# Inverse square roots in nine small VectorE steps in place of eleven, in a hybrid decoder layer on eight cores

## The chip, the cores and the metric

The kernel runs on the 8 cores of one Trainium2 chip (cores 0 to 3 are one die, 4 to 7 the other). Each core computes 64 of the 512 tokens and writes its own part of the output; the cores exchange nothing. The metric is the device time in microseconds (us) of the slowest core.

## The reference

One layer of a hybrid decoder, x of shape (1, 512, 1024), float32:

```python
h = x + hybrid_mixer(rmsnorm(x, norm1_g), ...)
h = h + conv_glu_ffn(rmsnorm(h, norm2_g), w_up, conv_ffn, w_down)
out = rmsnorm(h, norm_f)

def rmsnorm(x, g): return x * rsqrt(mean(x * x) + EPS) * g
def l2norm(x):     return x * rsqrt(sum(x * x) + EPS)
```

The mixer has three branches: a gated delta rule (4 heads of 128, its q and k normalised by l2norm, its output by rmsnorm), a gated short convolution, and attention with forget gates. The branches are gated, added and multiplied by w_o. The second half is an up projection to 2 x 2816 channels, a convolution over three tokens, a gate, and a down projection.

So an inverse square root is needed at six places: the rms of the input, the norms of k, the norms of q, the rms of the delta rule's output, the rms of the residual, and the rms of the final output.

## The kernel before, in words

The program writes the instruction streams of the engines by hand (one block for each engine in `build`), with semaphores between them. Each engine works strictly in its own order.

Weights stream from HBM in pieces of 1 MB into a ring of six, later eight buffers (SP, `fetch`, L402). A buffer is fetched again when its last reader is through: up to the output projection that is VectorE's split of a piece, then the branch matmuls, then the up projection's (`up_mm`), then the down projection's (`dn_mm`). For the first projections each weight is split in two parts for TensorE: ScalarE casts the high part (L974), VectorE subtracts to get the low part (`lo_first` L1338, `lo_second` L1345), and TensorE does three matmuls for each product (L454 to L456 for units, L484 to L486 for token-major groups).

VectorE computes every inverse square root itself, by `rsqrt(y, x, a, done)` at L1352: two integer instructions make a first guess from the bits of the number (L1353, L1354), and three steps of Newton follow, three instructions each (L1356, L1357, L1358). Every instruction except an end with a signal of its own goes through `link`, which adds to a semaphore and waits for it, so that the next one starts only when this one has ended. The tiles are tiny: 1 to 16 elements in each partition.

The six calls, with what stands around each:

1. L1379, tile `col`, after the column sums of squares (TensorE L521, `rstat_mm`). The result goes to `diag` (L1381), which TensorE turns into a row (`norm_row`, L527); VectorE copies that row to `rms_row` (L1384), scales the first unit with it (L1396) and makes the low part for which TensorE's third unit waits (L1338).
2. L1456, tile `nrm`, in `key_norms`, after unit 5. Two GpSimd instructions (L1264, which build rows from columns released by L1454) run beside it. Behind it on VectorE stand the scaling of the next unit (L1396), the low parts, the taps, and after two more units `v_rows(0)` with `kb` (L1476), for which TensorE's `kk` waits (L624).
3. L1575, tile `qst`, in `v_rq`, placed in the second chunk behind TensorE's `q_sums`. Behind it on VectorE stands a level of the triangular inverse (L1544, L1546), for which TensorE's L654 waits.
4. L1697, tile `ost`, after the squares of the delta rule's output (ScalarE L1181). Behind it stand two multiplications (L1699, L1701) and the first `gate_branch` (L1688), which frees the accumulator bank that TensorE's third branch product (L508) is to fill.
5. L1733, tile `rfac`, done signal `rf_ok`, in the up projection, after TensorE's `residual_sums` (L910). Its reader is ScalarE's `u_copy` (L1206), which also waits for both halves of the first pair of groups (`up_mm`).
6. L1797, tile `ffac`, done signal `ff_ok`, after the last matmuls (L958), the squares (ScalarE L1220) and their sum (TensorE L963). Its reader is the last VectorE work (L1802), and then the output is stored (L430).

Of the kernel before, what the change touches and what calls it, by code (L numbers as in the profile page):

```python
# [20 lines left out]
ALU = mybir.AluOpType  # L21
# [23 lines left out]
NLEV = 7  # L45
NEG = -1.0e30
GRP = 512
NARROW = 3 * H
KD = 4
WARM = 4  # L50
RING = 6
HALF_GRP = KT * GRP // 2

# [5 lines left out]
G_UP = 21  # L59
N_UP = 2 * FF // GRP  # L60
PAIRS = (N_UP + 1) // 2
# [51 lines left out]
def xt_at(h):  # L113
    return 2 * (1 - h % 2) + h // 2
FOLD_NARROW = slice(P - NARROW, P)

# [66 lines left out]
def build(nc, xT, xres_d, consts, masks_d, amask_d, params, w_small, gf_d, wstream, out):  # L183
    ctx = ExitStack()
    with ctx:
        def sb(name, shape, dt=F32, scope=ctx):
            return scope.enter_context(nc.sbuf_tensor(name, shape, dt))

        def overlay(*groups):
# [14 lines left out]
            [("kv", [P, 2 * H, T])],  # L204
            [("gf", [P, GRP]), ("xres", [P, D]), ("res", [P, D]), ("mgT_h", [P, KT, ROWS], F32R), ("mgT_l", [P, KT, ROWS], F32R)])
        ring = [sb(f"ring{s}", [P, HALF_GRP]) for s in range(RING)]
        cst = sb("cst", [P, NCONST, P])
        amask = sb("amask", [P, T])
        prm = sb("prm", [P, NPRM])
        ws = sb("ws", [P, KT, NARROW])  # L210
        ws2 = sb("ws2", [P, KT, 2 * NARROW], F32R)

# [18 lines left out]
            [("fk", [P, H, T]), ("fvt", [P, H, NT, P])],  # L231
            [("mg", [P, D]), ("mg2", [P, GRP]), ("u_own0", [P, GRP]), ("u_own1", [P, GRP]), ("u_halo0", [P, GRP // 2]), ("u_halo1", [P, GRP // 2])])
        u_own, u_halo = (u_own0, u_own1), (u_halo0, u_halo1)
# [44 lines left out]
        gn_half = sb("gn_half", [P, 1])  # L278
        fin = xres[:, 0:GRP]
        rst = sb("rst", [P, 8])  # L280
# [99 lines left out]
        def _(sp):  # L380
            def fetch(q):
                old = BEFORE[q]
                if q in MORE and BUFFER[q] == RING:
                    sp.wait_ge(sig["rows_mm"], NT)
                elif q in MORE:
                    complete(sp, A_GATE + 5)
                elif old is None:
                    pass
                elif G_BR <= old // 2 < G_O:
                    complete(sp, A_BR + old - 2 * G_BR)  # L390
                elif old // 2 >= G_DN:
                    sp.wait_ge(sig["dn_mm"], old - 2 * G_DN + 1)
                elif old // 2 >= G_UP:
                    u = old - 2 * G_UP
                    sp.wait_ge(sig["up_mm"], 2 * (u // 4) + (u % 4 // 2 if u // 4 < PAIRS - 1 else u % 4) + 1)
                else:
                    for p, (q_p, _) in enumerate(PIECES):
                        if q_p == old:
                            split_ready(sp, p, 0)
                            split_ready(sp, p, 1)  # L400
                c = q % 2 * HALF_GRP
                sp.dma_start(ring[BUFFER[q]][:, :], wstream[q // 2, :, c:c + HALF_GRP]).then_inc(ring_in[BUFFER[q]], 16)  # L402
# [10 lines left out]
            fetch(1)  # L413
            sp.dma_start(ws[:, :, :], w_small.rearrange("p (k c) -> p k c", c=NARROW)).then_inc(sig["ws_in"], 16)
            for q in range(2, HALVES):
# [10 lines left out]
            for n in range(2):  # L426
                sp.wait_ge(sig["out_ok"], n + 1)
                for hf in range(2):
                    c = slice(n * GRP // 2, (n + 1) * GRP // 2)
                    sp.dma_start(out[:, hf * GRP + n * GRP // 2:hf * GRP + (n + 1) * GRP // 2], fin[hf * OWN:(hf + 1) * OWN, c])\  # L430
# [21 lines left out]
        def _(pe):  # L452
# [83 lines left out]
            def narrow_columns():  # L536

                pe.wait_ge(sig["ws2_ok"], 1)
                for k in range(KT):
                    pe.matmul(fb[2][0:2 * NARROW, :], ws2[:, k, :], xg_h[:, k, :], start=k == 0, stop=False)  # L540
                    mm = pe.matmul(fb[2][0:2 * NARROW, :], ws2[:, k, :], xg_l[:, k, :], start=False, stop=k == KT - 1)
                mm.then_inc(sig["nar_mm"], 1)
# [782 lines left out]
        def _(dve):  # L1325
            links = [0]

            def link(ins):

                links[0] += 1  # L1330
                ins.then_inc(sig["v_chain"], 1)
                dve.wait_ge(sig["v_chain"], links[0])
# [19 lines left out]
            def rsqrt(y, x, a, done=None):  # L1352
                link(dve.tensor_scalar(a.bitcast(I32), x.bitcast(I32), 1, None, ALU.arith_shift_right))  # L1353
                link(dve.tensor_scalar(y.bitcast(I32), a.bitcast(I32), -1.0, float(0x5F3759DF), ALU.mult, ALU.add))  # L1354
                for n in range(3):
                    link(dve.tensor_tensor(a, y, y, ALU.mult))  # L1356
                    link(dve.scalar_tensor_tensor(out=a, in0=a, scalar=-0.5, in1=x, op0=ALU.mult, op1=ALU.mult))  # L1357
                    end = dve.scalar_tensor_tensor(out=y, in0=a, scalar=1.5, in1=y, op0=ALU.add, op1=ALU.mult)  # L1358
                    if n == 2 and done is not None:
                        end.then_inc(done, 1)  # L1360
                    else:
                        link(end)

            dve.wait_ge(sig["prm_in"], 16)
            dve.tensor_scalar(gn_half[:, :], prm[:, PRM["gdn_norm"]], 0.5, None, ALU.mult)
            for k in range(KT):
                dve.wait_ge(sig["xgh_ok"], k + 1)
                dve.scalar_tensor_tensor(out=xg_l[:, k, :], in0=x_in[:, k, :], scalar=prm_col("g1", k),
                                         in1=xg_h[:, k, :].bitcast(F32), op0=ALU.mult, op1=ALU.subtract).then_inc(sig["xgl_ok"], 1)
# [7 lines left out]
            dve.wait_ge(sig["rstat_mm"], 1)  # L1377
            link(dve.tensor_scalar(col[:, 0, :], fb[0][:, 0:NT], 1.0 / D, EPS, ALU.mult, ALU.add))
            rsqrt(col[:, 1, :], col[:, 0, :], col[:, 2, :])  # L1379
            dve.wait_ge(sig["cst_in"], 16)  # L1380
            dve.tensor_tensor(diag[:, :, :], tiles(ident, NT), heads(col[:, 1, :]), ALU.mult).then_inc(sig["diag_ok"], 1)  # L1381
# [66 lines left out]
            def key_norms():  # L1448

                dve.wait_ge(sig["stat_mm"], H)  # L1450
                rev = fb[1][:, 0:16].rearrange("p (n t i) -> p n t i", n=2, t=NT)
                dve.tensor_copy(bet[:, 2, :, 1::2], rev[:, 0])
                dve.tensor_copy(bet[:, 1, :, 0::2], g16[:, :, 0::2])
                dve.tensor_copy(bet[:, 1, :, 1::2], rev[:, 1]).then_inc(sig["brk_ok"], 1)  # L1454
                link(dve.tensor_scalar(nrm[:, 0, :], fb[0][:, 0:NT * H], 4.0 * EPS, None, ALU.add))
                rsqrt(nrm[:, 1, :], nrm[:, 0, :], nrm[:, 2, :])  # L1456
                rk = nrm[:, 1, :].rearrange("p (t h) -> p t h", h=H)
                link(dve.tensor_copy(gcols[:, :, Q_RK, :], rk))
                dve.tensor_tensor(gcols[:, :, Q_BRK, :], bet[:, 2, :, :], rk, ALU.mult).then_inc(sig["brk_ok"], 1)
                dve.wait_ge(sig["brk_ok"], 2)  # L1460
                link(dve.tensor_scalar(gcols[:, :, Q_HB, :], bet[:, 2, :, :], 0.5, None, ALU.mult))
# [109 lines left out]
            def v_rq(c):  # L1571

                dve.wait_ge(sig["qss_mm"], 1)
                link(dve.tensor_scalar(qst[:, 0, :], fb[2][:, 0:H], 4.0 * EPS, None, ALU.add))
                rsqrt(qst[:, 1, :], qst[:, 0, :], qst[:, 2, :])  # L1575
                dve.tensor_scalar(qst[:, 1, :], qst[:, 1, :], HD ** -0.5, None, ALU.mult).then_inc(sig["rq_ok"], 1)
# [129 lines left out]
            for n in range(2):  # L1706
                gate_branch(2, n)
                if n:
# [3 lines left out]
                                         in1=mgT_h[:, 4 * n:4 * n + 4, :].bitcast(F32), op0=ALU.mult, op1=ALU.subtract)\  # L1712
# [87 lines left out]
            for n in range(2):  # L1800
                c = slice(n * GRP // 2, (n + 1) * GRP // 2)
                dve.scalar_tensor_tensor(out=fin[:, c], in0=fb[2][:, c], scalar=ffac[:, 2:3], in1=gf[:, c],  # L1802
                                         op0=ALU.mult, op1=ALU.mult).then_inc(sig["out_ok"], 1)
# [119 lines left out]
```

## Time and profile before

| What | us |
|---|---|
| Median of 3 runs | 415.4 (413.47 to 418.44) |
| The profiled execution's own time | 415.76 |
| Span of its slowest core (core 4) | 414.0 |
| Spans of the eight cores | 409.3 to 414.0 |
| Busy in core 4: TensorE, VectorE, ScalarE, GpSimd | 384.5, 269.8, 161.6, 65.2 |

The profile's page and its rows are of core 4, the slowest, unless a row is said to be of another core. The span runs from the first to the last instruction of that core; 1.8 us of the execution's own time lie around it.

### The profile page before, as it was taken

The numbers are of one execution on the slowest core, as the hardware profiler recorded it, in microseconds if no ns is written. First come the engines' busy times: TensorE is split into PE (matmuls) and PEld (weight loads), VectorE is DVE, ScalarE is ACT, GpSimd is POOL, SyncE is SP. The second block draws the span as 40 slices with busy tenths as digits, with TensorE's granted clock in tenths as the row PEclk, the third lists the DMA queues.
The fourth block names the chain that finished last, engine by engine and source line by source line (L and its number), as shares of the span: only waits on it lengthen the run. The fifth ranks groups of instructions, "written<-read, shape, count | busy, mean of one in ns | idle before, by whom it ended". The sixth has DMA issues, their size and how long they took to land.

```text
span 414.0 us, 6332 instructions; the slowest of 8 cores (409.3 to 414.0 us)
## 1 busy us (share of the span) xinstructions
PE 384.5 (93%) x2388; PEld 265.6 (64%) x2388; DVE 269.8 (65%) x591; ACT 161.6 (39%) x332; POOL 65.2 (16%) x68
## 2 busy tenths in 40 slices
PE   6898999979999999999799889999999999999982
PEld 2665888768888888777587777785444444446320
DVE  2955899888468677898967978856565234434202
ACT  3711646233262445766657536751243110111000
POOL 2420011315502150043800213000000000000000
PEclk9598999989999999999989969999999999999997
DMA  7993522022053113656445763655999899999981
GB/s 197 316 340 140 184 103 85 18 101 71 32 183 123 30 74 103 211 197 203 173 148 199 295 196 108 217 192 184 296 358 348 301 322 325 339 345 341 341 315 25
DMA packets 13323, 83.61 MB, mean 202 GB/s; under 512 B 1579, under 2 KB 1963, under 8 KB 3821
## 3 DMA queue, kind: packets, MB, share of 16 engines
q1 hardware_dynamic: 13293, 83.21, 59.5%
q8 instruction: 19, 0.31, 0.3%
q14 instruction: 11, 0.09, 0.1%
HBM read 82.94 MB, written 0.26 MB: 201 GB/s over the span
## 4 chain that ended last, share of the span: by engine, by line
PE 64%; DVE 24%; DMA 5%; ACT 3%; issue 2%; SPq 0%; DVEq 0%; ACTq 0%
PE acc L936 10%; PE acc L508 5%; PE gb L940 5%; DVE w_l L1338 4%; PE acc L454 4%; DVE w_l L1345 4%; PE acc L456 4%; PE acc L484 4%; PE acc L455 4%; PE acc L485 4%; PE acc L486 4%; DMA ring<-wstream_in 3%; PE gb L654 3%; PE gb L671 2%; DMA x_in<-xT_in 2%
## 5 line engine op out<-in xcount | busy, mean ns | idle before, releaser
L974 ACT CAST w_h<-ring 128x512 fp32r<-128x512 f32 x144 | 86.8, 619 | 85.4 <-PE acc L456 39.5
L1338 DVE TENSOR_TENSOR w_l<-ring,w_h 128x512 fp32r<-128x512 f32 x72 | 54.1, 751 | 18.7 <-ACT w_h L974 18.2
L1345 DVE TENSOR_TENSOR w_l<-ring,w_h 128x512 fp32r<-128x512 f32 x72 | 54.2, 753 | 12.2 <-ACT w_h L974 12.1
L454 PE MATMUL acc<-xg_h,w_h 128*128 128x512 f32 x112 | 47.6, 425 | 2.1 <-DVE w_l L1338 2.1
L484 PE MATMUL acc<-w_h,xw_h 128*128 128x512 f32 x96 | 44.5, 463 | 4.4 <-DVE w_l L1338 4.4
L936 PE MATMUL acc<-ring,r 128*32 128x512 f32 (+1 forms) x384 | 46.9, 560 | 0.0
L1294 POOL TENSOR_TENSOR olev<-lt,msk 128x256 f32<-128x256 f32 x24 | 24.5, 1027 | 131.2 <-DVE lt L1499 80.2
L456 PE MATMUL acc<-xg_h,w_l 128*128 128x512 f32 x112 | 44.7, 399 | 0.0
L455 PE MATMUL acc<-xg_l,w_h 128*128 128x512 f32 x112 | 44.5, 397 | 0.0
L485 PE MATMUL acc<-w_l,xw_h 128*128 128x512 f32 x96 | 39.3, 409 | 0.0
L486 PE MATMUL acc<-w_h,xw_l 128*128 128x512 f32 x96 | 38.9, 405 | 0.0
L940 PEld LDWEIGHTS gb<-ring,r 128*32 128x32 f32 x384 | 12.5, 110 | 25.3 <-issue 23.9
L1742 DVE TENSOR_TENSOR yc<-fb,prm 128x256 f32<-128x256 f32 x11 | 4.7, 425 | 36.0 <-PE fb L902 35.9
L940 PE MATMUL gb<-ring,r 128*32 128x256 f32 (+1 forms) x384 | 27.8, 361 | 0.0
L454 PEld LDWEIGHTS acc<-xg_h,w_h 128*128 128x128 f32 x112 | 21.5, 192 | 6.5 <-DVE w_l L1338 2.9
L484 PEld LDWEIGHTS acc<-w_h,xw_h 128*128 128x128 f32 x96 | 19.0, 198 | 9.6 <-DVE w_l L1338 5.8
L456 PEld LDWEIGHTS acc<-xg_h,w_l 128*128 128x128 f32 x112 | 21.4, 191 | 5.0
L455 PEld LDWEIGHTS acc<-xg_l,w_h 128*128 128x128 f32 x112 | 21.6, 193 | 3.5
L486 PEld LDWEIGHTS acc<-w_h,xw_l 128*128 128x128 f32 x96 | 18.7, 195 | 4.7
L958 PE MATMUL fb<-ring,hT 128*64 128x512 f32 x88 | 19.9, 597 | 1.4 <-DMA ring<-wstream_in 1.4
L485 PEld LDWEIGHTS acc<-w_l,xw_h 128*128 128x128 f32 x96 | 18.9, 197 | 3.3 <-issue 1.0
L654 PEld LDWEIGHTS gb<-xi,olev 128*128 128x128 f32 x96 | 14.3, 196 | 7.3 <-issue 5.8
(295 smaller groups left out, 648.1 us busy)
## 6 DMA issues: line engine op xcount, KB each, us to landing
ring<-wstream_in SPq DMA_DIRECT2D x74, 1024.0 KB, 8.7
x_in<-xT_in SPq DMA_DIRECT2D x4, 512.0 KB, 8.8
ring<-wstream_in SPq DMA_DIRECT2D x2, 512.0 KB, 9.2
msk<-masks_in SPq DMA_DIRECT2D x1, 832.0 KB, 9.5
cst<-consts_in SPq DMA_DIRECT2D x1, 384.0 KB, 12.4
xres<-xres_in SPq DMA_DIRECT2D x1, 264.0 KB
amask<-amask_in SPq DMA_DIRECT2D x1, 256.0 KB, 22.7
gf<-gf_in SPq DMA_DIRECT2D x1, 256.0 KB, 10.7
```

The costliest lines, as they stand in the source:

```text
L454: pe.matmul(o, wh, xh, start=start, stop=False)
L455: pe.matmul(o, wh, xl, start=False, stop=False)
L456: return pe.matmul(o, wl, xh, start=False, stop=stop)
L484: pe.matmul(o, xh[:, k, :], h, start=k == 0, stop=False)
L485: pe.matmul(o, xh[:, k, :], l, start=False, stop=False)
L486: pe.matmul(o, xl[:, k, :], h, start=False, stop=k == KT - 1).then_inc(sig["w_used"], 1)
L654: mm = pe.matmul(gb[0][:, P * i:P * i + P], olev[lev % 2][:, i, :], interleaved(xi, lev, i), start=True, stop=True)
L936: pe.matmul(own[HALF * j:HALF * (j + 1), 0:n], r32[:, k, t:t + HALF], w[j // 2], start=k == 0, stop=k == KT - 1)
L940: mm = pe.matmul(halo[HALF * j:HALF * (j + 1), 0:n // 2], r32[:, k, 0:HALF], w[j // 2][:, c:c + n // 2], start=k == 0, stop=k == KT - 1)
L974: act.copy(w_h[place(p)][:, piece_half(hf)], piece_raw(p, hf)).then_inc(sig["hi_ok"], 1)
L1338: dve.tensor_tensor(w_l[place(p)][:, c], piece_raw(p, 0), w_h[place(p)][:, c].bitcast(F32), ALU.subtract)\
L1345: dve.tensor_tensor(w_l[place(p)][:, c], piece_raw(p, 1), w_h[place(p)][:, c].bitcast(F32), ALU.subtract)\
```

## The change

`rsqrt` keeps its two integer instructions and its last three (with other constants). The first two steps of Newton, six instructions, become one step of third order with four instructions. All six places call the same function, so each has nine instructions in place of eleven. Nothing moves, and no wait on another engine is added or removed.

```diff
+CUBIC = (0.3751396041, -3.3358129386, 5.0014890059)
...
             def rsqrt(y, x, a, done=None):
                 link(dve.tensor_scalar(a.bitcast(I32), x.bitcast(I32), 1, None, ALU.arith_shift_right))
                 link(dve.tensor_scalar(y.bitcast(I32), a.bitcast(I32), -1.0, float(0x5F3759DF), ALU.mult, ALU.add))
-                for n in range(3):
-                    link(dve.tensor_tensor(a, y, y, ALU.mult))
-                    link(dve.scalar_tensor_tensor(out=a, in0=a, scalar=-0.5, in1=x, op0=ALU.mult, op1=ALU.mult))
-                    end = dve.scalar_tensor_tensor(out=y, in0=a, scalar=1.5, in1=y, op0=ALU.add, op1=ALU.mult)
-                    if n == 2 and done is not None:
-                        end.then_inc(done, 1)
-                    else:
-                        link(end)
+                link(dve.tensor_tensor(a, y, y, ALU.mult))
+                link(dve.tensor_tensor(a, a, x, ALU.mult))
+                link(dve.scalar_tensor_tensor(out=a, in0=a, scalar=CUBIC[1], in1=a, op0=ALU.add, op1=ALU.mult))
+                link(dve.scalar_tensor_tensor(out=y, in0=a, scalar=CUBIC[2], in1=y, op0=ALU.add, op1=ALU.mult))
+                link(dve.tensor_tensor(a, y, y, ALU.mult))
+                link(dve.scalar_tensor_tensor(out=a, in0=a, scalar=-0.5 * CUBIC[0] ** 3, in1=x, op0=ALU.mult, op1=ALU.mult))
+                end = dve.scalar_tensor_tensor(out=y, in0=a, scalar=1.5 * CUBIC[0], in1=y, op0=ALU.add, op1=ALU.mult)
+                if done is not None:
+                    end.then_inc(done, 1)
+                else:
+                    link(end)
```

## Rows read from the trace of the kernel before

**Rows 1.** The page's chain that ended last, shares of the span by engine.

```profile
PE 64%; DVE 24%; DMA 5%; ACT 3%; issue 2%; SPq 0%; DVEq 0%; ACTq 0%
```

**Rows 2.** Spans and granted clock by core: the slowest core.

```profile
core 4: 414.0 us, clock 0.961
```

**Rows 3.** Timeline at place 1. Columns: start, us, engine, line, what [idle before <-releaser].

```profile
28.23 0.16 DVE L1358 SCALAR_TENSOR_TENSOR col<-col 128x4 f32<-128x4 f32 x1
28.29 0.39 PE L455 MATMUL gb<-xg_l,w_h 128*128 128x512 f32 x1
28.43 0.69 DVE L1381 TENSOR_TENSOR diag<-cst,col 128x512 f32<-128x512 f32 x1
28.51 0.39 PE L456 MATMUL gb<-xg_h,w_l 128*128 128x512 f32 x1
...
29.17 1.12 PE L527 MATMUL fb<-diag,cst 128*128 128x512 f32 x2 [0.27 <-DVE diag L1381]
...
32.41 0.50 PE L454 MATMUL acc<-xg_h,w_h 128*128 128x512 f32 x1 [2.11 <-DVE w_l L1338]
```

**Rows 4.** Timeline at place 2 and where its queue ends.

```profile
70.85 1.04 POOL L1264 TENSOR_TENSOR row_hi<-msk,gch 128x512 fp32r<-128x512 f32 x1
70.87 1.06 DVE L1357 SCALAR_TENSOR_TENSOR nrm<-nrm 128x16 f32<-128x16 f32 x1
...
73.17 0.18 DVE L1357 SCALAR_TENSOR_TENSOR nrm<-nrm 128x16 f32<-128x16 f32 x1
...
73.38 0.18 DVE L1358 SCALAR_TENSOR_TENSOR nrm<-nrm 128x16 f32<-128x16 f32 x1
...
74.84 0.69 DVE L1396 TENSOR_TENSOR yq<-acc,rms_row 128x512 f32<-128x512 f32 x1
...
85.27 2.08 PE L624 MATMUL gb<-kb,kv 128*128 128x128 f32 x8 [2.20 <-DVE kb L1476]
```

**Rows 5.** Timeline at place 3.

```profile
158.58 0.41 DVE L1544 TENSOR_TENSOR xi<-xi,gb 128x256 f32<-128x256 f32 x1
...
159.17 0.65 PE L654 MATMUL gb<-xi,olev 128*128 128x128 f32 x4
```

**Rows 6.** Timeline at place 4, from three windows (a group cut by a window's end).

```profile
281.45 7.03 PE L508 MATMUL acc<-ring,scT 128*128 128x512 f32 x16
...
287.71 0.68 DVE L1688 SCALAR_TENSOR_TENSOR mg<-tg,acc 128x512 f32<-128x512 f32 x1
287.89 0.59 PE L508 MATMUL acc<-ring,scT 128*128 128x512 f32 x1
...
288.49 0.67 PE L508 MATMUL acc<-ring,fxT 128*128 128x512 f32 x1
```

**Rows 7.** Timeline at place 5.

```profile
327.83 0.16 DVE L1358 SCALAR_TENSOR_TENSOR rfac<-rfac 128x2 f32<-128x2 f32 x1
...
328.42 0.69 ACT L1206 ACTIVATE u_own<-acc,rfac 128x512 f32<-128x512 f32 x1 [7.39 <-PE gb L940]
```

**Rows 8.** Timeline at place 6.

```profile
408.94 0.16 DVE L1358 SCALAR_TENSOR_TENSOR ffac<-ffac 128x1 f32<-128x1 f32 x1
409.13 0.88 DVE L1802 SCALAR_TENSOR_TENSOR xres<-fb,ffac,gf 128x256 f32<-128x256 f32 x2
```

**Rows 9.** Windows: PE, PEld, DVE, ACT, POOL busy (x), clock, DMA share, GB/s.

```profile
322.00:326.00 4.00, 4.00 (x52) 1.76 (x48) 0.30 (x2) 0.00 (x0) 0.00 (x0) 1.00 0.71 229
340.00:380.00 40.00, 40.00 (x504) 18.80 (x493) 15.39 (x48) 6.11 (x15) 0.00 (x0) 1.00 1.00 336
```

**Rows 10.** Chain in order of time: the last stretch that is a transfer's.

```profile
389.87 13.76 DMA ring<-wstream_in
```

**Rows 11.** Place 2's matmuls in core 0.

```profile
84.79 1.16 PE L624 MATMUL gb<-kb,kv 128*128 128x128 f32 x8 [2.19 <-DVE kb L1476]
```

**Rows 12.** The first instruction of place 4: core 4, then core 0.

```profile
283.73 0.17 DVE L1696 TENSOR_SCALAR ost<-ost 128x4 f32<-128x4 f32 x1 [1.34 <-ACT o_b L1181]
...
279.75 0.17 DVE L1696 TENSOR_SCALAR ost<-ost 128x4 f32<-128x4 f32 x1 [1.35 <-ACT o_b L1181]
```

## The prediction

> **What bounds the kernel now.** I read the spans of the cores first, then the page's chain, then the chain in order of time, and then the timeline around each of the six calls. The chain is 64% TensorE and 24% VectorE, with 5% of transfers [rows 1]. So neither engine is the bound throughout. A saved VectorE step is worth something only at a place where TensorE, or the end, waits for what VectorE does behind it. Reading by share (VectorE busy for 65% of the span) would tell nothing here: the question is what waits behind each of the six calls.
>
> The last third is another matter. From 340 to 380 the DMA share is 1.00 at 336 GB/s, and the last long piece of the chain is a transfer of 13.76 us that starts at 389.87 [rows 9, 10]. There the matmuls no longer set the pace; the weights do. But the stream had room at 322 to 326: its share was 0.71, at 229 GB/s [rows 9]. A fetch is issued when a matmul or a split has released a buffer. A stream with gaps was waiting for such releases. So a gain made before about 326 moves the releases and with them the start of the gapless stretch, and reaches the end. A gain inside the gapless stretch would be lost. One made after the last transfer counts in full.
>
> **What one removed step is worth.** The steps are tied by semaphores, so start to start counts, not the 0.16 us that one is busy. With 4 elements a step starts 0.20 after the one before (28.23 to 28.43), with 16 elements 0.21 (73.17 to 73.38), with one 0.19 (408.94 to 409.13) [rows 3, 4, 8]. Two steps fewer are 0.39 to 0.42 at a place. The change also turns one scalar-tensor-tensor instruction into a tensor-tensor instruction. In this case the other tensor-tensor steps of the function start at the same pitch in the same timelines; I cost that at nothing. All six calls together save 12 steps and some 2.4 us of VectorE time. That is not the gain.
>
> A rule to weigh here: the Trainium skill, page "VectorE: DVE Perf Modes", section "The TRN2 errata", lists for VectorE from SBUF to SBUF 58 cycles plus one for each element at 0.96 GHz, an estimated 65 ns for 4 elements; by that the sum below would be near 0.6 us. The same section has (N+151)/0.96 ns for a float32 tensor-tensor instruction, which is 161 ns, and the row at 28.23 shows 0.16. The row decides against the first figure.
>
> **Place by place.**
>
> Place 1 (`col`). TensorE's L527 waits for `diag`. Its matmuls before start 0.22 apart (28.29, 28.51), so it would be free at 28.73 and starts at 29.17: 0.44 of waiting by starts, 0.27 by the profile's own modelled ends [rows 3]. Two steps fewer bring `diag` 0.39 earlier. That fits in by starts, and by the other reading only 0.27 does. I take 0.39, because the matmuls in the rows before do follow each other at 0.22. What follows (the row, its copy, the scaled unit, the low part, then L454 at 32.41 after 2.11 idle [rows 3]) is one chain with nothing beside it.
>
> Place 2 (`nrm`). Behind the call VectorE's queue goes on with L1396, and at its end stands `kb`, for which TensorE's L624 waits 2.20 us [rows 4]. A removed step counts: 0.42. One thing could spoil it. Two of the old steps (70.87 and the next) took about 1 us rather than 0.18, each ending with a GpSimd instruction of 1.04 us beside it [rows 4]. Removing steps does not remove this: the fourth step still starts at 70.87, and the two blocked ones are merely other steps. If a tensor-tensor step were not blocked there, the fourth would end 0.9 earlier but the fifth would be caught and then the sixth, so 0.2 more would be gained; if the new order met one more GpSimd instruction, up to 1.0 would be lost. GpSimd's next pair is released by the result itself and shifts with it, so I take 0.42.
>
> Place 3 (`qst`). The next VectorE instruction, `xi`, is behind this call and would start up to 0.39 earlier. It starts at 158.58 and is done at 158.99, and its reader L654 starts at 159.17 without a recorded wait for VectorE, behind other matmuls [rows 5]. TensorE's own queue is the cover. Zero. Without that cover it would be 0.39.
>
> Place 4 (`ost`). Behind the call VectorE releases the bank at 288.39 (287.71 plus 0.68), and the first matmul into it starts at 288.49. The sixteen before it start 0.43 apart, the last at 287.89, so TensorE would be free at 288.32 [rows 6]. The wait is not recorded as one, since a modelled end covers it, but 0.17 is lost. With the bank freed at 288.00 all of that 0.17 returns and TensorE is then late itself, so the other 0.22 is hidden. Bounds 0 and 0.39.
>
> Place 5 (`rfac`). The result is ready at 327.99; its reader starts at 328.42, released by TensorE's L940 [rows 7]. Zero; the cover is 0.4 us of matmuls.
>
> Place 6 (`ffac`). After the last matmul there is nothing but this chain and the output [rows 8]. 0.39, with nothing to hide it.
>
> **Sum.** 0.39 + 0.42 + 0 + 0.17 + 0 + 0.39 = 1.37 us. The profiled execution took 415.76, of which the sum makes 414.4. That execution stood 0.36 above the median of the runs, 415.4; from the median it is 414.0, and I forecast that.
>
> **Rivals.**
>
> *The stream eats it.* If the transfers were the bound from 284 on, the 0.98 of places 1, 2 and 4 would be given back as a longer wait for the last pieces, and only place 6 would stay: 415.4 - 0.39 = 415.0. For it: share 1.00 from 340 on and the 13.76 of transfer in the chain. Against it: the share of 0.71 at 322 to 326, which is over 1 us of room in 4 us [rows 9, 10].
>
> *One half-speed stretch fewer.* TensorE waits 2.20 us at L624 in core 4, and its eight matmuls then take 2.08; in core 0, after a wait of 2.19, the same take 1.16 [rows 4, 11]. So core 4, the slowest, had its clock at the lower level of 1.2 GHz there and lost 0.92. With place 2 shortened this wait is some 1.8. If the clock then stays up in all cores, the slowest gains 0.9 more: 413.1. For it: the wait really shrinks. Against it: core 0 shows that as long a wait need not cost anything, and another core may be the slowest next.
>
> *A longer half-speed stretch, slower than before.* From L624 to place 4 core 4 took 198.46 us and core 0 194.96 [rows 4, 11, 12]: 3.50 more, 0.92 of it L624, the other 2.6 in later stretches at the lower level (core 4's mean granted clock is 0.961 [rows 2]). The change moves all work of the middle by 0.8 us against whatever sets the clock. If the slowest core gets one more such stretch than in the runs before, the time is 414.0 + 2.6 = 416.6. It decides as soon as the additional loss exceeds the 1.37 gained. For it: the runs before already spread from 413.47 to 418.44. Against it: nothing in the change makes TensorE wait longer anywhere.
>
> *Fewer places count.* If places 1 and 4 go by the less favourable reading, the sum is 1.1 and not 1.37: 414.3. That lies within the forecast.
>
> **How the numbers follow.** The forecast with its small variants has 0.58; the stream 0.12; one stretch fewer 0.16; one more 0.14. One per cent, about what a measurement of this kernel can tell from no change, is 4.2 us. The largest gain that the terms allow is 1.37 plus 0.2 and 0.2 (places 2 and 4 at their upper bounds) plus 0.9, or 2.7; so faster by over 1% needs luck of the runs, and gets 0.05; slower by over 1% needs more than two long stretches, 0.03; no difference that can be told, 0.92. The median of a few runs may itself lie 1 to 2 us off by these stretches, so the range goes from 411.9 to 416.7: below, the case with one stretch fewer and 1.2 for the runs; above, the case with one more.
>
> **What would show it.** In the profile after: nine steps at each place at the old pitch; L1381's successor on TensorE with a wait near 0 in place of 0.27; two steps of about 1 us still among the nine of place 2, and the wait at L624 near 1.8; the same distance from place 3 to its L654, with TensorE unchanged; the matmul after the sixteen of L508 following at 0.43; ScalarE's first copy of the up projection still released by TensorE; the last transfer ending as much earlier as the up projection started; and VectorE's part of the tail 0.39 shorter. The forecast is wrong if the start of the up projection comes 1 us earlier and the last transfer does not, or if place 2 is not shorter by 0.4.

## The result and the profile after

The changed kernel takes 413.47 us (median of 22 runs, 411.48 to 414.78), the kernel before 414.79 in as many. One run of the kernel before, at 428.89, fell in a slower state of the chip and is left out of the ratio. The ratio of the means (413.47 and 415.01) is 0.9963, with an interval of 0.9949 to 0.9976. That is 1.54 us (1.0 to 2.1): a small gain, and one that the measurement can tell from none. The medians differ by 1.32. The forecast was 1.37 us, and 414.0 as the time.

First the chain and the slowest core. Core 5 is now the slowest. In the profile before it was core 4 [rows 2], so rows of the two profiles must not be subtracted clock time from clock time. Only distances inside one stage can be compared.

```profile
PE 65%; DVE 23%; DMA 5%; ACT 3%; issue 2%; SPq 0%; DVEq 0%; ACTq 0%
```

```profile
core 5: 411.5 us, clock 0.966
```

Place 1, timeline of core 5 (start, us, engine, line; lines behind the call are numbered higher by one, or by four on VectorE):

```profile
26.78 0.16 DVE L1362 SCALAR_TENSOR_TENSOR col<-col 128x4 f32<-128x4 f32 x1
...
27.46 0.39 PE L457 MATMUL gb<-xg_h,w_l 128*128 128x512 f32 x1
27.72 1.12 PE L528 MATMUL fb<-diag,cst 128*128 128x512 f32 x2
```

Before, L527 came 0.66 after the start of the last matmul and showed a wait of 0.27 [rows 3]. Now L528 comes 0.26 after it and shows none.

Place 2, the same columns:

```profile
69.44 1.04 POOL L1265 TENSOR_TENSOR row_hi<-msk,gch 128x512 fp32r<-128x512 f32 x1
69.46 1.06 DVE L1357 TENSOR_TENSOR nrm<-nrm 128x16 f32<-128x16 f32 x1
...
70.44 1.04 POOL L1265 TENSOR_TENSOR row_lo<-msk,gcl 128x512 fp32r<-128x512 f32 x1
...
70.55 0.96 DVE L1358 SCALAR_TENSOR_TENSOR nrm<-nrm 128x16 f32<-128x16 f32 x1
...
71.55 0.17 DVE L1359 SCALAR_TENSOR_TENSOR nrm<-nrm 128x16 f32<-128x16 f32 x1
...
83.44 2.08 PE L625 MATMUL gb<-kb,kv 128*128 128x128 f32 x8 [2.18 <-DVE kb L1480]
```

The fourth step is now a tensor-tensor instruction, and it starts 0.02 after GpSimd's and takes 1.06 us, as the scalar-tensor-tensor instruction did [rows 4]. The next takes 0.96 beside GpSimd's second. The wait at L625 is 2.18 here and not 1.8.

Places 3 and 4:

```profile
156.22 0.41 DVE L1548 TENSOR_TENSOR xi<-xi,gb 128x256 f32<-128x256 f32 x1
...
157.20 0.61 PE L655 MATMUL gb<-xi,olev 128*128 128x128 f32 x4
...
279.55 7.03 PE L509 MATMUL acc<-ring,scT 128*128 128x512 f32 x16
...
285.40 0.68 DVE L1692 SCALAR_TENSOR_TENSOR mg<-tg,acc 128x512 f32<-128x512 f32 x1
...
285.99 0.59 PE L509 MATMUL acc<-ring,scT 128*128 128x512 f32 x1
...
286.42 1.45 PE L509 MATMUL acc<-ring,fxT 128*128 128x512 f32 x3
```

`xi` is now ready 0.57 before L655, where it was ready 0.18 before L654 [rows 5]: the 0.39 went into slack. At place 4 the bank is free at 286.08 (285.40 plus 0.68), the matmul into it starts at 286.42, and that is 0.43 after the one before it. TensorE sets the time now.

Places 5 and 6, and behind them, in a fence of their own, two windows (PE, PEld, DVE, ACT, POOL busy, clock, DMA share, GB/s):

```profile
325.27 0.16 DVE L1362 SCALAR_TENSOR_TENSOR rfac<-rfac 128x2 f32<-128x2 f32 x1
...
326.25 0.69 ACT L1207 ACTIVATE u_own<-acc,rfac 128x512 f32<-128x512 f32 x1 [7.39 <-PE gb L941]
...
404.78 0.16 DVE L1800 TENSOR_SCALAR ffac<-gb 128x1 f32<-128x1 f32 x1 [17.74 <-PE gb L964]
...
406.51 0.16 DVE L1362 SCALAR_TENSOR_TENSOR ffac<-ffac 128x1 f32<-128x1 f32 x1
...
406.70 0.88 DVE L1806 SCALAR_TENSOR_TENSOR xres<-fb,ffac,gf 128x256 f32<-128x256 f32 x2
```

```profile
320.00:324.00 4.00, 4.00 (x52) 1.80 (x48) 0.43 (x3) 0.00 (x0) 0.00 (x0) 1.00 0.66 236
360.00:380.00 20.00, 20.00 (x296) 10.69 (x292) 8.41 (x27) 3.04 (x7) 0.00 (x0) 1.00 0.99 343
```

And the chain in order of time, its last stretch that is a transfer's (start, us):

```profile
387.70 13.89 DMA ring<-wstream_in
```

`u_own` is still released by TensorE, with the result 0.8 ahead of it (it was 0.4 [rows 7]). The tail from the first step to `xres` is 1.92. The windows show the same picture as before [rows 9]: a gap in the stream ahead of the up projection, a full stream in it. The last transfer ends at 401.59, 75.34 after `u_own`; before it was 403.63, 75.21 after it [rows 7, 10]. It moved with the up projection (2.04 and 2.17 earlier). Only part of that is the change: core 5 reaches the first instruction of place 1 at 24.99 where core 4 of the kernel before reached it at 26.05, 1.06 later and ahead of anything that was changed.

A table of distances says more than one core's rows. Each is start to start, from the same two instructions in both kernels (line numbers of before), and steady over the eight cores to 0.05 us where no range is given. "With none" are the cores without a stretch at the lower clock in that stage, "like cores" those with the same number of them:

```
stage                              before   after   difference
L1378 to L1381 (place 1)             2.38    1.98    -0.40
L1381 to L1455, cores with none     40.03   40.03     0    (up to 40.06 and 40.08)
L1455 to L1461 (place 2)             4.59    4.17    -0.42
L1461 to L624                       10.64   10.64     0
L624 to L1574, cores with none      69.82   69.81     0    (up to 69.90 in both)
L1574 to L1576 (place 3)             2.37    1.98   (-0.39)
L1574 to L1696, like cores         125.12  125.06    -0.06 (place 3 net; 125.02 to 125.24, 124.97 to 125.18)
L1696 to L1688 (place 4)             3.98    3.59   (-0.39)
L1696 to L910                       41.28   41.03    -0.25 (place 4 net)
L910 to L1206 (place 5)              3.39    3.39     0
L1206 to L1220, mean of cores       78.21   77.66   (77.2 to 78.7 and 76.5 to 79.4 in single cores)
L1796 to L1802 (place 6)             2.31    1.92    -0.39
```

The terms make 0.40 + 0.42 + 0 + 0.25 + 0 + 0.39 = 1.46 us, or 1.52 with the 0.06 of place 3, which is less than the 0.2 by which single cores differ there. The runs have 1.54, with an interval 1.1 us wide, so that the agreement is closer than they can show. The distances tell 1.46 from 1.37; they price each place. Whether all of it reaches the end hangs on L1206 to L1220, where the weights stream. That stage contains TensorE's waits for the last pieces (L958):

```profile
L958 PE MATMUL fb<-ring,hT 128*64 128x512 f32 x88 | 19.9, 597 | 1.4 <-DMA ring<-wstream_in 1.4
L959 PE MATMUL fb<-ring,hT 128*64 128x512 f32 x88 | 19.7, 595 | 1.7 <-DMA ring<-wstream_in 1.7
```

These are the pages' rows before (core 4) and after (core 5); behind the second bar stands TensorE's idle time, all of it ended by a transfer. Over the eight cores the waits are 1.39 to 2.97 before, 2.37 in the mean, and 0.87 to 2.18 after, 1.80 in the mean. Without them the stage is 75.84 and 75.86. So the waits did not grow, as they would have if the stream had taken the gain back.

### The profile page after: what moved, and what is told of

It is laid out like the page before. It is cut to its first block, busy times and chain, and to the rows that moved or that the text cites. A ratio compares the mean times of both kernels' runs of the same rounds, so it can differ in the third digit from the quotient of the medians.

```text
span 411.5 us, 6320 instructions; the slowest of 8 cores (406.9 to 411.5 us)
## 1 busy us (share of the span) xinstructions
PE 381.6 (93%) x2388; PEld 264.4 (64%) x2388; DVE 267.5 (65%) x579; ACT 161.5 (39%) x332; POOL 64.5 (16%) x68
## 4 chain that ended last, share of the span: by engine, by line
PE 65%; DVE 23%; DMA 5%; ACT 3%; issue 2%; SPq 0%; DVEq 0%; ACTq 0%
PE acc L937 10%; PE acc L509 5%; PE gb L941 5%; DVE w_l L1339 4%; PE acc L455 4%; DVE w_l L1346 4%; PE acc L457 4%; PE acc L485 4%; PE acc L456 4%; PE acc L486 4%; PE acc L487 4%; DMA ring<-wstream_in 3%; PE gb L655 3%; PE gb L672 2%; DMA x_in<-xT_in 2%
## 5 line engine op out<-in xcount | busy, mean ns | idle before, releaser
L655 PEld LDWEIGHTS gb<-xi,olev 128*128 128x128 f32 x96 | 14.4, 196 | 7.1 <-issue 5.6
```

Of the source, the lines that this page charges most:

```text
L655: mm = pe.matmul(gb[0][:, P * i:P * i + P], olev[lev % 2][:, i, :], interleaved(xi, lev, i), start=True, stop=True)
```

## The experiments

My theory was the sum by places, with nothing given back by the stream. The main rival was that the stream takes back what is saved ahead of the up projection, so that only place 6 stays.

**Which places count.** The new function at some places only. `OLD` names those that keep the eleven steps.

```
-def rsqrt(y, x, a, done=None):
+def rsqrt(y, x, a, done=None, place=0):
...
+    if place in OLD:
+        for n in range(3):
...
-OLD none
+e1_tail_only: OLD = (1, 2, 3, 4, 5)   e3_front_only: OLD = (3, 5, 6)   e2_visible: OLD = (3, 5)
```

> The nine-step function at place 6 alone (ffac), the old eleven steps at places 1 to 5. My sum: only the 0.39 us of the tail, a ratio to before of 0.9991. The rival in which the weight stream gives back all that is gained before it: this kernel is as fast as the whole change, 0.9963. In the trace both say the same of the tail: 1.92 us from the first VectorE instruction behind the last sum to the output instruction, in place of 2.31.

> The nine-step function at places 1, 2 and 4, the old one at 3, 5 and 6. My sum: 0.40 + 0.41 + 0.25 = 1.06 us reaches the end, ratio 0.9974. The rival of the stream: those gains end in a longer wait for the last pieces of weights, ratio 1.000. In the trace, for each core, the time from place 4's first instruction to the last sum (124.3 us on average before) should fall by only 0.25 by my theory and grow by 0.8 by the rival, since the earlier places are gained ahead of it.

> The nine-step function at places 1, 2, 4 and 6, the old one at places 3 and 5, which I costed at nothing. My sum: the same as the whole change, 0.9963. If the shorter calls at places 3 and 5 do count (up to 0.39 each), this kernel is up to 0.8 us slower than the whole change, 0.998. In the trace, the time from place 3's first instruction to place 4's first should not differ from that of the changed kernel by more than 0.1 in cores with the same clock.

Measured, all on one chip with the kernel before at 415.56:

```
e1_tail_only    0.9991  [0.9967, 1.0015]
e3_front_only   0.9982  [0.9956, 1.0009]
e2_visible      0.9964  [0.9940, 0.9987]
```

The tail alone gives 0.4 us, where the rival needs the whole 1.5 (0.9963, just outside the interval). The tail in its trace, core 7:

```profile
406.54 0.16 DVE L1814 TENSOR_SCALAR ffac<-gb 128x1 f32<-128x1 f32 x1 [18.93 <-PE gb L966]
...
408.27 0.16 DVE L1376 SCALAR_TENSOR_TENSOR ffac<-ffac 128x1 f32<-128x1 f32 x1
408.46 0.88 DVE L1820 SCALAR_TENSOR_TENSOR xres<-fb,ffac,gf 128x256 f32<-128x256 f32 x2
```

From 406.54 to 408.46 are 1.92, and in the front-only kernel the same stretch is 2.32. The ratio of the front alone is too close to 1 to decide anything by itself. Its trace does: from place 4 to place 6 the mean over the cores is 123.67, where the kernel before has 124.06; had the stream taken back the 0.8 of places 1 and 2, it would be longer, not shorter. All kernels here without something added at place 5 or behind it are alike from L1206 to L1220, where the stream is full. The stage has means of 77.7 to 78.2 in the eight of them with the new front, and 78.2 and 78.4 in the two with the old one. TensorE's waits for the last pieces are 1.8 to 2.4 in the eight. That scatter is the floor for what can be read of this stage. The kernel with places 3 and 5 left old has 0.9964, as the whole change (0.9963), but its interval would admit the 0.998 of the rival too. Its traces settle it: place 3 to place 4 is 124.99 to 125.20 in like cores, L910 to L1206 is 3.39, both as in the changed kernel. So four places carry the gain.

**A single place, lengthened.** Steps whose result is thrown away stand behind the two integer steps of one place, the rest being the changed kernel. They measure how much a place passes on.

```
     link(dve.tensor_scalar(y.bitcast(I32), a.bitcast(I32), -1.0, float(0x5F3759DF), ALU.mult, ALU.add))
+    for _ in range(EXTRA.get(place, 0)):
+        link(dve.tensor_tensor(a, y, y, ALU.mult))
...
+e7_p2_plus20: EXTRA = {2: 20}   e4_p4_plus10: EXTRA = {4: 10}   e6_p3_plus10: EXTRA = {3: 10}   e5_p5_plus20: EXTRA = {5: 20}
```

> The whole change, and twenty more steps (a product of the first guess with itself, thrown away) at place 2. They leave the output as it is. By the pitch of 0.21 the call is 4.15 us longer; some of the twenty, and not the steps of the function, will now stand beside the two GpSimd instructions. My theory: what happens ahead of the last third passes to the end one for one, so the time is the changed kernel's plus 4.1, a ratio to before of 1.006. Rival: the weight stream has slack of 2 us or more, and at most half of it is seen, ratio 1.001 or less.

> The whole change, and ten more thrown-away steps at place 4, just as the weight stream fills up. The bank is released 1.95 us later, of which TensorE had about 0.3 in hand, so the branch products start 1.65 to 1.75 us later. My theory: the stream still waits for releases in this stretch, and the end moves by the same 1.7, ratio 1.0005. Rival (the stream is the bound from here on): the end does not move, ratio 0.9963, and the stretch of the up and down projections gets 1.7 us shorter from ScalarE's first copy to its last squares (77.7 on average in the changed kernel).

> The whole change, and ten more thrown-away steps at place 3. The call is 1.95 us longer. I costed the two removed steps here at nothing, since TensorE reaches the reader of the next level about 0.4 us after it could. So of the 1.95 at most 0.4 to 0.5 are hidden and 1.4 to 1.6 reach place 4: the time from place 3's first instruction to place 4's first is 126.5 in a core whose clock behaves as in the changed kernel's 125.0, and the ratio is 1.000. Rival (this place has more cover than that, for instance a microsecond or more of other matmuls): under 0.5 us reaches place 4 and the ratio stays below 0.998.

> The whole change, and twenty more thrown-away steps at place 5: the result comes 3.9 us later, and its reader on ScalarE had 0.75 in hand, TensorE's first turn of the up projection another 1.4. So TensorE is held for about 1.7 us at 331 us. My theory: from here on the transfers set the pace, so less than half of this reaches the end (under 0.8 us, ratio 0.998 or less). Rival: TensorE sets the pace to the end and all 1.7 arrive, ratio 1.0005. Either way ten such steps would have been free, and so are the two that the change removes.

All four ran on one chip, with the kernel before at 415.51. "Added" and "passed on" are distances against the changed kernel's, from the place to the first point behind it that all share.

```
              ratio    interval           added at the place   passed on in the trace
e7 place 2    1.0058   [1.0025, 1.0091]   4.20                 4.2 to 4.3 (to L624)
e4 place 4    1.0015   [0.9995, 1.0036]   1.96                 1.84 (to L910)
e6 place 3    1.0000   [0.9979, 1.0020]   1.97                 1.6 (to place 4, see below)
e5 place 5    1.0026   [1.0004, 1.0049]   3.9 (20 at 0.195)    3.2 (L910 to L1206, 3.39 to 6.60)
```

Against the whole change (0.9963) e7 is 0.0095 slower, 3.9 us, give or take 1.5: place 2 passes everything on. Place 4 passes on all but 0.12 and place 3 all but 0.4. So places 3 and 5, though they give nothing when shortened, are not free when lengthened. Place 5 has 0.7 us of cover since the change (3.9 added, 3.2 arrive at its reader), place 3 has 0.4.

The 1.6 of place 3 cannot be read against the changed kernel, as no core of e6 has the same number of stretches at the lower clock between places 3 and 4. Cores of e7 and e8, alike there, do: with two such stretches 126.48 to 126.64 against 128.02 to 128.23 in e6, with none 123.57 and 123.61 against 125.21.

The last of the four was aimed at the stream. Since the share was 1.00 from 340 on, I had expected less than half of a delay at 330 to arrive. That fell: from place 4 to place 6 the trace is 126.41 against 123.25, 3.2 more, and the ratio says 2.6. But that ScalarE's copy is 3.2 late and the end as well is chance. TensorE stands still for only 1.89, in each of the eight cores; the rest of the 3.2 was covered. In cores 0 and 6, whose clock does not fall behind that wait, L1206 to L1220 is 76.53 and 76.06, some 1.4 below the changed kernel's 77.66, so 1.8 to 1.9 of the 3.2 arrives: the hold. In the other six the clock falls and the stage has a mean of 78.07, 1.8 more. So the hold arrives whole, and in six cores the price of the lower clock comes on top. Core 5 is one of the six:

```profile
331.24 0.30 PE L903 MATMUL fb<-cst,u_own 128*128 128x128 f32 x1 [1.89 <-ACT u_halo L1210]
```

```profile
332.00:336.00 4.00, 4.00 (x32) 1.12 (x28) 1.82 (x5) 0.31 (x1) 0.00 (x0) 0.62 0.73 295
336.00:340.00 4.00, 4.00 (x50) 2.05 (x50) 2.16 (x7) 0.31 (x1) 0.00 (x0) 0.95 0.36 106
```

The first row is the timeline's, the others are windows. After the wait of 1.89 TensorE's clock is at its lower level for most of 332 to 336 (granted 0.62, 32 matmuls where 50 follow in the next four us). The stream's share falls to 0.73 and then 0.36. It had no work waiting: a fetch is issued when a matmul gives its buffer back, and those came later. TensorE's waits for the last pieces are as long as ever in this kernel (1.91 in the mean), so the whole stream moved with TensorE.

**Where the stream takes over.** Two kernels hold TensorE inside the up projection, once near 338 and once near 373, with 16 thrown-away ScalarE copies ahead of an `u_copy`.

```
+    if m == 4:                       # m == 1 in e11_hold_m1
+        act.wait_ge(sig["up_mm"], 2 * m + 2)
+        for i in range(16):
+            act.copy(fst[:, 0, :], ea[:, :]).then_inc(sig["hold"], 1)
+            act.wait_ge(sig["hold"], i + 1)
     u_copy(m)
```

> The whole change at all six places, and sixteen thrown-away small copies on ScalarE before its copy of the second pair of groups of the up projection (near 337 us); 0.2 to 0.3 each, so that copy comes 3.2 to 4.8 us late and TensorE, which has some 1.4 in hand, is held by 2 to 3.4 us, one pair after the hold of the run before. Theory, after that run: the stream has no backlog yet at this point, a release that comes late leaves the transfers idle, and the whole hold reaches the end, ratio 1.001 to 1.005. Rival: from 340 us on the stream is the bound (its share was 1.00), less than a third of the hold arrives, ratio 0.999 or less.

> The same sixteen copies before the fifth pair (near 373 us). Theory: TensorE waits for the last pieces of the down projection by 5 us in all anyway, so a hold of 2 to 3.4 us this late is taken from those waits: less than a third of it arrives, ratio 0.999 or less, and the share of the transfers stays near 1.00 after it. Rival: the stream follows TensorE's releases to the end, and the whole hold arrives, ratio 1.001 to 1.005.

The early hold (e11) gave a ratio of 1.0 [0.9952, 1.0048], too wide to use. In its profile cores 0 to 2 lost more clock behind the hold (0.945 to 0.962 over the span), so I read cores 3 to 7. TensorE stood still for 2.3 us, and L1206 to L1220 has a mean of 79.24 where the changed kernel has 77.66: 1.6 arrives, 70%, or 1.0 if set against the highest of the eight kernels above (78.2). The expectation, that all of it arrives, missed. The late hold (e10) has 1.0010 [0.9981, 1.0040]. Its windows, core 7:

```profile
372.00:376.00 4.00, 0.46 (x11) 0.28 (x4) 0.00 (x0) 3.27 (x14) 0.00 (x0) 1.00 1.01 350
376.00:380.00 4.00, 4.00 (x44) 2.88 (x42) 2.34 (x7) 0.31 (x1) 0.00 (x0) 0.59 0.97 338
...
392.00:400.00 8.00, 8.00 (x40) 2.62 (x38) 0.00 (x0) 0.00 (x0) 0.00 (x0) 1.00 0.72 243
```

TensorE does nothing for 3.5 us, and then has 4 us with a clock of 0.59. The stream goes on at 0.97 to 1.01 all the while, which is what a queue of issued fetches looks like. It shows its gap only at the end, in 392 to 400. L1206 to L1220 is 80.32 in the mean, 2.66 more than in the changed kernel. What became of the rest stands in the page's row of L958's matmuls (L962 here), which is that of core 1, as in all eight cores:

```profile
L962 PE MATMUL fb<-ring,hT 128*64 128x512 f32 x88 | 19.3, 593 | 0.0
```

The waits for the last pieces are gone. Without waits the stage is 80.32 here and 75.86 in the changed kernel, so TensorE lost 4.5 us; 1.8 of that was taken from the waits, and 2.7 arrives. The expectation, less than a third, missed; it had counted some 5 us of such waits, where the matmuls have 1.8. Its rival, the whole, missed as well. All eight cores have 80.30 to 80.34, where the changed kernel's have 76.5 to 79.4: TensorE, which is alike in all of them, sets the end again. In e11's cores 3 to 7 the waits are down to 1.28 in the mean.

So at 330 the stream hides nothing, at 340 a part, and at 373 as much as TensorE waits for it at the end. The three delays differ in size as well as in place, so no share should be read from them. A delay at 373 smaller than these waits was not run, nor a saving there; by this account both would be lost, but that is not shown.

**The two long steps of place 2.** Two of the nine steps take about 1 us beside GpSimd. The theory was that these are the same whatever the steps do, and go only if GpSimd's two instructions go. ScalarE can build the same rows, one head at a time (e8, with the new function everywhere; e9 moves the second pair too).

```
 GpSimd:
     for j in range(2):
         row_columns(j)
-        prep(0, j)
+        if j not in (0,):            # (0, 1) in e9_rows01_act
+            prep(0, j)
 ScalarE:
+    def first_rows(j):
+        act.wait_ge(sig["gcl_ok"], 2 * j + 2)
+        act.wait_ge(sig["cst_in"], 32)
+        for part, cols in ((row_hi[j], gch), (row_lo[j], gcl)):
+            for h in range(H):
+                mm = act.activation(part[:, h, :], msk[:, M_TRI + h % 2, :] if j == 0 else ident, ACT.Copy,
+                                    scale=cols[:, 0, j, h:h + 1].bitcast(F32))
+        mm.then_inc(sig["prep_ok"], 1)
```

> The whole change, and the first chunk's two row tiles of the decays (two GpSimd instructions of 1.04 us beside place 2) are made by ScalarE in eight small ones instead, in a stretch in which it is idle for 3.5 us. My theory: the two VectorE steps of about 1 us at place 2 are blocked by exactly those GpSimd instructions, so all nine steps take 0.2 and the call is 1.65 us shorter; TensorE's wait at L625 (about 1.8 us) covers that, so the end comes up to 1.65 us earlier, ratio 0.992. Rival A: the steps are slow for another reason (the operands), then the two slow steps stay and the ratio is 0.9963. Rival B: the call is shorter but TensorE or ScalarE is late next, and less than 0.5 us of it reaches the end, ratio 0.995 or more.

> The whole change, and both pairs of row tiles of the first chunk made by ScalarE instead of GpSimd. The second pair beside GpSimd still blocks two wide VectorE instructions for 1.5 us together in the run with one pair moved. If VectorE alone sets this stretch, another 1.5 us are gained, ratio 0.987. Against it: ScalarE then makes the second pair some 2.5 us later than GpSimd did, TensorE waits for it with only 1.4 us in hand and ScalarE's own tanh comes 0.6 late; then the gain is lost, ratio 0.990 to 0.993. I expect the latter.

> Both pairs of row tiles by ScalarE as in the run before, with the old eleven steps at place 2 and the nine-step function at the other five. With both pairs moved, ScalarE works without a pause from the first row tile to the last (6 us), and TensorE waits for its last tile, not for VectorE. My theory: the 0.42 of place 2 is then hidden, and the time from place 2's first instruction to TensorE's kb matmuls stays at 13.0 us; ratio as in the run before within the noise (0.986 to 0.990). Rival: the columns of place 2 still release that chain, and the time is 13.4.

Moving one pair (e8) gives 0.9904 [0.9869, 0.9939] against the kernel before: 411.7 us, on the chip where e2_visible has 413.8. It is faster than the changed kernel too, as the two intervals (0.9869 to 0.9939, 0.9949 to 0.9976) do not meet: 2.4 us by the ratios, give or take 1.5, 2.2 between these two medians, and 1.7 by the distances below. Its place 2, core 0:

```profile
69.18 0.18 DVE L1386 TENSOR_TENSOR nrm<-nrm 128x16 f32<-128x16 f32 x1
...
69.39 0.17 DVE L1387 SCALAR_TENSOR_TENSOR nrm<-nrm 128x16 f32<-128x16 f32 x1
...
70.24 1.28 ACT L1024 ACTIVATE row_hi<-msk,gch 128x128 fp32r<-128x128 f32 x4
...
71.46 1.04 POOL L1284 TENSOR_TENSOR row_hi<-cst,gch 128x512 fp32r<-128x512 f32 x1
...
81.49 1.16 PE L627 MATMUL gb<-kb,kv 128*128 128x128 f32 x8 [1.39 <-DVE kb L1509]
```

Both steps are back at 0.18 and 0.17, and the call is 2.51 in place of 4.17: 1.66 us, all of it passed on, since L1461 to L624 stays 10.64. The wait ahead of L627 is down to 1.39, and in none of the eight cores did the matmuls behind it take 2.08.

Moving both pairs (e9) gives 0.9864 [0.9794, 0.9935], 410.7 us, which looks like 1.0 to 1.6 more. The trace doesn't bear that out: the call is 2.50 and L1461 to L624 is 10.50, so only 0.15 more. VectorE's `kb` is 1.3 earlier than in e8 (11.08 behind the first instruction of place 2, and 12.41 in e8), but TensorE is now late itself, because ScalarE's row tiles are:

```profile
75.98 0.50 PE L600 MATMUL gb<-row_hi,ones_r 128*128 128x512 f32 x1 [1.10 <-ACT row_lo L1024]
...
79.19 0.68 DVE L1509 TENSOR_TENSOR kb<-kv,gb 128x512 f32<-128x512 f32 x1
...
81.11 1.06 PE L627 MATMUL gb<-kb,kv 128*128 128x128 f32 x8
```

Before L627 there is no wait. With few runs and an interval of 1.4%, I take e9 as e8 or slightly better. e12 is e9 with the eleven old steps at place 2 alone. It ran on another chip, which granted TensorE less clock in the last third for both kernels (the kernel before took 423.3), and has 0.9944 [0.9913, 0.9975], above the 0.986 to 0.990 expected. With so few runs, and the end of the kernel slowed, I read its distances alone. Its distances are 2.92 + 10.08 = 13.00, and e9's are 2.50 + 10.50 = 13.00. In both, and in all sixteen cores, L600 starts 7.85 to 7.88 behind the first instruction of place 2, after a wait of 1.10 to 1.12 for ScalarE's `row_lo`. So once ScalarE's row tiles, and TensorE behind them, set the pace there, the two steps removed at place 2 are worth nothing.

## Why the prediction was right, and where a step of it was wrong

**Place 1, 0.39 forecast, 0.40 measured.** Two readings stood against each other: 0.44 of waiting by starts or 0.27 by the modelled ends. The starts were right, and the 0.40 is still whole at place 2 (L1381 to L1455 is 40.03 in both kernels).

**Place 2, 0.42 forecast, 0.42 measured.** It passes to the end whole, by e7 as well. That the blocked steps are "merely other steps" held, for a tensor-tensor as for a scalar-tensor-tensor instruction. The case in which the fourth step escapes did not come up. What I had left unsaid is their price: e8 puts it at 1.66 us, more than the whole change gave.

**The wait at L624.** I wrote that it would shrink to 1.8, and it stayed at 2.17 to 2.21 in all cores. The step that failed is this: I moved VectorE's `kb` earlier by 0.4 and left TensorE where it was. But TensorE has a wait ahead of this one, for GpSimd's `row_lo`, and GpSimd starts from the very result of the call. It was 0.98 at L597 of the kernel before, and is 0.57 at L598: there TensorE got the 0.42 back. Both sides of the later wait moved by the same amount. The first row is of core 4 before, the second of core 5 after:

```profile
77.79 0.50 PE L597 MATMUL gb<-row_hi,ones_r 128*128 128x512 f32 x1 [0.98 <-POOL row_lo L1267]
...
75.95 0.50 PE L598 MATMUL gb<-row_hi,ones_r 128*128 128x512 f32 x1 [0.57 <-POOL row_lo L1268]
```

The sum was not touched, since what counted was the start of L624. But the rival "one half-speed stretch fewer" lost its premise: two cores of the profiled execution (1 and 5) still have 2.08 us matmuls there, after waits of 2.21 and 2.18. In e8 TensorE comes to that first wait too late to wait (L600 starts at 74.95 in core 0 with none recorded), so its side can't follow the result any more; there the second wait fell to 1.39.

**Place 3, 0 forecast, 0 within what can be told.** In like cores the distance from place 3 to place 4 is 0.06 shorter in the mean, and single cores of one kernel differ by 0.2. The forecast had taken the queue ahead of `xi`'s reader as the cover, and e6 finds 0.4 of it.

**Place 4, 0.17 forecast, 0.25 measured.** The mechanism was right: 0.17 came back at the start of the branch product (from the first matmul of L508 to the first into the freed bank 7.04 before [rows 6], and 286.42 - 279.55 = 6.87 after). The term was under-sized by 0.08, because the successor of a matmul that has waited starts later too: from the first matmul into that bank to the sixteenth it is 6.52 us before and 6.45 after, in all eight cores, and the second comes 0.50 to 0.51 behind the first before and 0.43 after. In e4, where the bank comes 1.75 late, it is 0.50 to 0.51 again.

**Place 5, 0 forecast, 0 measured.** Released by TensorE, before and after.

**Place 6, 0.39 forecast, 0.39 measured.** e1 has it alone.

**The stream.** The forecast that it takes nothing back held, and the rival fell by e1, e3 and the waits at L958. But the sentence "there the matmuls no longer set the pace; the weights do", said of 340 on, was too strong. A hold of 2.3 us there arrives for the larger part (1.0 to 1.6), and one at 330 entirely. Even at 373 the stream covers 1.8 us and no more. A share of 1.00 told only that fetches were queued, not that TensorE's releases had ceased to matter. The argument from the gap at 322 to 326 was right.

**Longer or fewer half-speed stretches.** Neither rival came. The slowest core after (core 5) has as many such stretches as the slowest before (core 4), in the same stages. Between place 1 and place 2 a stretch that costs 1.6 us occurs in 6 of 8 cores before and in 4 after; but e1, which has the old place 1, has it in 4, and kernels with the new place 1 in 1 to 6. That is scatter. A share of a few tenths of the 1.54 could still be due to it, as the interval is 1.1 wide.

**What can be told.** The prediction took one per cent, 4.2 us, for about what a measurement can tell from no change. With 22 runs the interval is 0.3% wide, and a change of 0.4% stands clear of none.

**The rule weighed in the prediction.** The 65 ns for 4 elements does not show. The nine steps of `col`, `qst` and `ost` are 0.16 us each and start 0.20 apart, so two removed steps gave 0.40 and 0.39, never 0.2. The Trainium skill, page "VectorE: DVE Perf Modes", section "The TRN2 errata", says of that row itself that it comes out too low for a single instruction, whose fixed part was measured at about 150 cycles. So it was no rival to begin with. (The row at 28.23 that was set beside the tensor-tensor figure is a scalar-tensor-tensor instruction; tensor-tensor steps take 0.16 to 0.18 as well.)

The Trainium skill, page "SBUF — State Buffer", section "SBUF: two separate sides", has VectorE and GpSimd share a port pair under an exclusive lock, held for a whole instruction by whichever starts first; a VectorE instruction with two inputs in SBUF needs it against a GpSimd instruction that reads SBUF. The rows of place 2 agree: 1.06 us for 16 elements beside GpSimd's 1.04, for both kinds of instruction, and 0.18 in e8, where GpSimd's work was elsewhere.

## What to carry to other kernels

A short chain of tiny dependent steps is worth its number of steps times their start-to-start distance, and only at places where somebody waits; list the places, and for each ask what starts next and how late it already was. Look in the same chain for a step that takes five times its due first: here the two steps beside GpSimd cost 1.66 us, four times what removing two steps brought at that place. When a producer moves earlier, move the whole graph behind it before saying that a wait shrinks. And before you call a stream with a share of 1.00 the bound, add up how long the matmuls wait for its last pieces: here 1.8 us, and that is all that it covered.

## What I had not expected of the hardware

- A DMA share of 1.00 did not mean that a delay of TensorE is free. A hold of 1.9 us at 330 arrived whole, one of 2.3 near 340 for the larger part, and of 4.5 lost near 373 all but 1.8, which is what TensorE had waited for the last pieces. The gap then shows up elsewhere, in 392 to 400 with a share of 0.72.
- The price of a hold can be nearly twice its length: behind the same wait of 1.89 six of eight cores had their clock at the lower level for a stretch (granted 0.62 in 332 to 336 in core 5) and took 1.8 us more than the two that had not.
- A matmul that had waited was followed after 0.50 to 0.51 us where the pitch is 0.43, for a wait of 0.17 and for one of 1.75. The wait avoided at place 4 was worth 0.08 us more than its length.
- Of two waits of 2.2 us ahead of the same eight matmuls one is followed by 1.16 us of work and the other by up to 2.08. Over all traces with a wait of 2.2 there that happened in 27 of 80 cores; in the four kernels where the wait is 1.41 or less (e7, e8, e9, e12), in none of 32. In these four, what runs ahead of the wait was changed too, so that the shorter wait is the reason is not shown.
